# Second feed-forward of an encoder layer, run as a stream of steps inside the rounds of its sparse attention

## Chip, cores and metric

One Trainium2 chip, all 8 of its cores, one program on each: every core has one prompt sequence of 2048 tokens and four sample sequences of 32 tokens, 17 tiles of 128 tokens in all (tile 16 is the sample tile). The cores don't exchange data. The metric is the device time of the slowest core in microseconds (us).

## What is computed

One layer, for prompt and samples alike, cut to what matters:

```python
x = post_norm(x, swiglu(modulate(x, sh1, sc1), f1_gate, f1_up, f1_down), 1.0 + gt1, 0.5, ln1_g, ln1_b)
rq, rk, rv, rg, aq, ak, av, iq, ik, iw = mixer_inputs(modulate(x, sh2, sc2), pos, w_in)
o_ret, o_att = retention(...), dsa_attend(...)
x = post_norm(x, einsum('btm,md->btd', concat([o_ret, o_att]), w_out), 1.0 + gt2, 1.0, ln2_g, ln2_b)
x = post_norm(x, swiglu(modulate(x, sh3, sc3), f2_gate, f2_up, f2_down), 1.0 + gt3, 0.5, ln3_g, ln3_b)

def post_norm(x, out, gate, weight, g, b):
    return layer_norm(ALPHA * x + weight * gate[:, None, :] * out, g, b)
def swiglu(h, w_gate, w_up, w_down):
    return (silu(h @ w_gate) * (h @ w_up)) @ w_down
```

D is 1024, the inner width 2816 (22 chunks of 128). `dsa_attend` scores all admissible keys with a small indexer of eight heads, keeps the 256 best of each query (of 2048, or 2080 for a sample), and attends over them.

## The kernel before, in words

Five engines run in order, each from its own queue, and meet through semaphores: PE (matmul), ACT (ScalarE), DVE (VectorE), POOL (GpSimd) and SP, which issues DMAs. Four stages follow each other. The functions whose names end in `_pe`, `_act` and so on write the queue of one engine.

1. `ffn_stage` with f = 0: tiles in blocks of 6, 6 and 5; for each of 22 chunks gate (L394) and up (L398) into two pairs of PSUM banks, silu on ACT (L443), product on DVE (L462) into H; then the down projection (L412), 22 matmuls for each half of a tile, and `post_dve`, `post_act`, `post_pool` for gate, residual and normalisation. Weights come by DMAs of POOL (L474, L475) that cast them from float32.
2. `mix_stage`: projections, rotary, retention. Tile by tile, 19 us each; PE's line is L620.
3. `core_stage`: the sparse attention. `rounds` runs NT + 3 = 20 rounds. In round r, `s1s` scores the keys for tile SEQ[r], `s1b` searches the threshold of tile SEQ[r - 1], `s2m` turns its mask for tile SEQ[r - 2] and `s2` attends (for the sample tile `s2s`, four parts at r - 2 = 0 to 3), and `rb` does output projection (L1776), residual and normalisation of SEQ[r - 3]. `merged` weaves the parts by their counts of steps, the same way for each engine. The search is a bisection of 18 steps (NIT): DVE counts part of the keys over the threshold (L1324), ACT the rest (L1352), ACT then takes the sign (L1357) and moves the threshold (L1359), for which the next scan waits. Tiles 0 and 1 have no search.
4. X2S is loaded back, and `ffn_stage` with f = 1 is the second feed-forward.

Buffers that matter: G, two PSUM banks for transposes and output projection, freed in turn (`g_free`); W, two pairs of banks for scores; XR, two tiles of residual; SR and HB, which hold the samples' cached keys and values. The merge and the bisection step, in three places:

```python
        x = min(gens, key=lambda x: x[2] / float(x[1]))                        # merged: the part least far along goes next
                        dve.wait_ge(s["thr"], th0[p] + it) if th0[p] + it else None      # s1b_dve, before each scan
                        act.wait_ge(s["bq"], b + 6 + it)                                  # s1b_act, before the sign
```

## Time and profile before

| | us |
|---|---|
| median of 3 runs | 2827.08 (2822.87 to 2965.39) |
| profiled execution, its own time | 2827.84 |
| its span, slowest core (of 2799.3 to 2826.4) | 2826.4 |
| PE busy | 1902.7 (67%) |
| ACT busy | 1159.4 (41%) |
| DVE busy | 1092.9 (39%) |
| POOL busy | 717.2 (25%) |

The shares are means over four stages that differ; the sparse attention runs from about 1184 to 2225 us, the second feed-forward from there to the end. Line numbers in the profile are those of the kernel before; in the changed kernel lines of the sparse attention stand 25 to 30 further down.

### The profile page before, as it was taken

Reading aid. Unit: us, or ns where it says so; the run is one execution under the profiler, and the core shown is the slowest. Engines: PE = TensorE matmul, PEld = TensorE weight load, DVE = VectorE, ACT = ScalarE, POOL = GpSimd, SP = SyncE. Lnnn points to the kernel's source line nnn. Section 1 sums busy time; section 2 is a strip of 40 time slices with the busy share of each in tenths; the row PEclk is TensorE's granted clock in tenths of the full one; section 3 lists DMA queues with packets and bytes.
Section 4 is the critical chain, followed back from the end, with each engine's and each line's share of the span. In section 5 each row is a group of like instructions: output and inputs, shape, how many; then the busy total and the mean of one; then the engine's idle time right before and its main releaser. Section 6 shows DMA issues by size and latency. Waiting matters only on the chain.

```text
span 2826.4 us, 41859 instructions; the slowest of 8 cores (2799.3 to 2826.4 us)
## 1 busy us (share of the span) xinstructions
PE 1902.7 (67%) x13623; PEld 1016.2 (36%) x13623; DVE 1092.9 (39%) x2057; ACT 1159.4 (41%) x2569; POOL 717.2 (25%) x692
## 2 busy tenths in 40 slices
PE   0165999989638999633556454554543459999997
PEld 0132545545214555312332221222222235555453
DVE  0000242331304555334465766666666111322324
ACT  0030131231114555344677677787876311322311
POOL 0001141231514555423232111111111211422413
PEclk9997999999869999765766665665666589999999
DMA  8969717547292242474872101001001696366380
GB/s 195 164 89 135 99 51 103 77 75 90 70 147 79 83 113 76 80 66 49 89 82 39 35 22 42 22 22 42 22 19 36 180 145 87 60 95 93 64 108 38
DMA packets 297083, 224.83 MB, mean 80 GB/s; under 512 B 96470, under 2 KB 258083, under 8 KB 296872
## 3 DMA queue, kind: packets, MB, share of 16 engines
q0 software_dynamic: 250256, 129.27, 36.9%
q1 hardware_dynamic: 46616, 92.88, 9.8%
q8 instruction: 116, 1.90, 0.3%
q14 instruction: 95, 0.78, 0.1%
HBM read 306.87 MB, written 44.50 MB: 124 GB/s over the span
## 4 chain that ended last, share of the span: by engine, by line
PE 48%; DMA 15%; issue 12%; DVE 10%; ACT 10%; POOL 3%; another core or an unknown queue 1%; DVEq 1%; ACTq 0%; SPq 0%; POOLq 0%
PE p_pY L412 11%; PE p_pA L394 10%; PE p_pB L398 10%; PE p_Gr L620 6%; DVE s_M L1324 5%; DMA s_WU<-f2u 4%; DMA s_WC<-w_cond 3%; PE p_G L1776 3%; ACT s_BS L1359 2%; DMA s_WU<-f1u 2%; ACT s_BS L1357 2%; DMA s_X<-xin 2%; DMA s_WR<-w_in 2%; ACT s_xmT L429 1%; ACT s_R L1249 1%
## 5 line engine op out<-in xcount | busy, mean ns | idle before, releaser
L394 PE MATMUL p_pA<-s_xmT,s_WG 128*128 128x512 bf16 (+2 forms) x2112 | 380.0, 324 | 101.7 <-DMA s_WU<-f2u 42.2
L462 DVE TENSOR_TENSOR s_H<-s_S,p_pB 128x512 bf16<-128x512 f32 (+2 forms) x264 | 140.4, 533 | 677.7 <-PE p_pB L398 621.1
L1324 DVE TENSOR_SCALAR_CACHE_REDUCE s_M<-s_I,s_BS 128x1568 bf16<-128x1568 f32 (+14 forms) x270 | 330.1, 1222 | 177.3 <-ACT s_BS L1359 170.3
L443 ACT ACTIVATE s_S<-p_pA 128x512 f32<-128x512 f32 (+2 forms) x264 | 124.6, 473 | 604.9 <-PE p_pA L394 604.9
L398 PE MATMUL p_pB<-s_xmT,s_WU 128*128 128x512 bf16 (+2 forms) x2112 | 370.9, 319 | 0.0
L412 PE MATMUL p_pY<-s_WD,s_H 128*128 128x512 bf16 x1496 | 327.1, 379 | 0.0
L394 PEld LDWEIGHTS p_pA<-s_xmT,s_WG 128*128 128x128 bf16 x2112 | 193.7, 99 | 252.1 <-issue 124.4
L398 PEld LDWEIGHTS p_pB<-s_xmT,s_WU 128*128 128x128 bf16 x2112 | 195.1, 98 | 137.3 <-issue 8.5
L412 PEld LDWEIGHTS p_pY<-s_WD,s_H 128*128 128x128 bf16 x1496 | 146.3, 98 | 170.7
L1249 ACT ACTIVATE s_R<-p_W 128x1024 bf16<-128x1024 f32 (+4 forms) x180 | 158.0, 884 | 36.8 <-PE p_W L1219 21.7
L620 PE MATMUL p_Gr<-s_WA,s_XMr 128*128 128x512 bf16 (+1 forms) x680 | 143.8, 356 | 26.9 <-DMA s_WA<-w_in 16.6
L429 ACT ACTIVATE s_xmT<-p_tp,s_MODT 128x128 bf16<-128x128 f32 (+1 forms) x320 | 109.9, 472 | 116.0 <-PE p_tp L376 116.0
L1352 ACT ACTIVATE s_M<-s_I,s_BS 128x512 bf16<-128x512 f32 (+7 forms) x270 | 147.3, 545 | 19.9 <-POOL s_I L1369 4.8
L1410 PE MATMUL p_O<-s_Vaug,s_E 128*128 128x65 bf16 x1088 | 71.9, 219 | 113.1 <-DVE s_E L1531 69.5
L1204 PE MATMUL p_IA<-s_R,s_DIAG 128*128 128x512 bf16 (+4 forms) x360 | 122.1, 447 | 35.2 <-ACT s_R L1249 17.9
L1474 ACT ACTIVATE s_E<-p_W 128x1024 bf16<-128x1024 f32 (+1 forms) x144 | 138.7, 964 | 11.3 <-PE p_W L1426 11.1
L620 PE MATMUL p_Gr<-s_WR,s_XMr 128*128 128x512 bf16 x544 | 133.0, 389 | 4.3 <-DMA s_WR<-w_in 3.5
L1839 POOL TENSOR_SCALAR s_mv<-s_mv 128x1 f32<-128x1 f32 x17 | 5.1, 299 | 511.2 <-DVE s_mv L1812 511.2
L1110 PE MATMUL p_G<-s_identb,s_M 128*128 128x128 bf16 x152 | 20.3, 304 | 167.0 <-DVE s_M L1329 163.4
L1357 ACT ACTIVATE s_BS<-s_BS 128x1 f32<-128x1 f32 x270 | 79.4, 294 | 116.1 <-DVE s_M L1324 111.4
L474 POOL DMA_DIRECT2D s_WG<-f1g x33 | 29.1, 883 | 340.8 <-PE p_pB L398 315.7
L1359 ACT ACTIVATE s_BS<-s_BS,s_HK 128x1 f32<-128x1 f32 x270 | 104.7, 388 | 25.7 <-ACT s_BS L1357 0.7
(203 smaller groups left out, 2781.8 us busy)
## 6 DMA issues: line engine op xcount, KB each, us to landing
s_WC<-w_cond POOLq DMA_DIRECT2D x9, 2048.0 KB, 23.6
s_WG<-f1g POOLq DMA_DIRECT2D x33, 512.0 KB, 6.0
s_WU<-f1u POOLq DMA_DIRECT2D x33, 512.0 KB, 7.8
s_WG<-f2g POOLq DMA_DIRECT2D x33, 512.0 KB, 6.7
s_WU<-f2u POOLq DMA_DIRECT2D x33, 512.0 KB, 8.5
s_X<-xin SPq DMA_DIRECT2D x17, 512.0 KB, 13.5
xs_scratch<-s_X SPq DMA_DIRECT2D x17, 512.0 KB, 2.6
s_Xm<-xs_scratch SPq DMA_DIRECT2D x17, 512.0 KB, 3.6
```

The source lines that it names most:

```text
L394: i = pe.matmul(a[:, 0:sn], lhsT=WG[slot][:, kc, cc * 128:(cc + 1) * 128], rhs=xmT[:, kc, s0:s0 + sn], start=(kc == 0), stop=(kc == 7))
L398: i = pe.matmul(b[:, 0:sn], lhsT=WU[slot][:, kc, cc * 128:(cc + 1) * 128], rhs=xmT[:, kc, s0:s0 + sn], start=(kc == 0), stop=(kc == 7))
L412: i = pe.matmul(pY[half][:, :], lhsT=H[:, c, li * 128:(li + 1) * 128], rhs=WD[:, c, half * 512:(half + 1) * 512], start=(c == 0), stop=(c ...
L429: i = act.activation(out=xmT[:, kc, li * 128 + c0:li * 128 + c1], in_=tp[half][:, q, c0:c1], func=AF.Identity, scale=MODT[:, jsc * 8 + kc, ...
L462: dve.tensor_tensor(out=H[:, c, s0:s0 + sn], in0=S[mm % 2][:, 0:sn], in1=pB[mm % 2][:, 0:sn], op=ALU.mult).then_inc(s["h"], 1)
L620: i = pe.matmul(G[k][:, 0:n], lhsT=XM[b % 2][:, kc, :], rhs=w[:, kc, c0:c0 + n], start=(kc == 0), stop=(kc == 7))
L1249: act.activation(out=R[v % 3][:, :, 0:n], in_=W[u.w % 2][:, :, 0:n], func=AF.Relu, scale=0.125).then_inc(s["w_sb"], 1)
L1324: dve.tensor_scalar(out=M[:, 0:n1], in0=x[:, 0:n1], scalar1=BS[:, 3:4], scalar2=0.5 * (nk - n1) - TOPK + 0.5, op0=ALU.is_gt, op1=ALU.add, ...
L1352: act.activation(out=M[:, n1:nk], in_=x[:, n1:nk], func=AF.Sign, scale=-1.0, bias=BS[:, 3:4], accum_out=BS[:, 5:6]).then_inc(s["sg"], 1)
L1357: act.activation(out=BS[:, 6:7], in_=BS[:, 5:6], func=AF.Sign, scale=-0.5, bias=BS[:, 4:5]).then_inc(s["sg"], 1)
L1359: act.activation(out=BS[:, 3:4], in_=BS[:, 6:7], func=AF.Identity, scale=HK[:, it + 1:it + 2], bias=BS[:, 3:4]).then_inc(s["thr"], 1)
L1474: act.activation(out=ev, in_=wv, func=AF.Exp, scale=0.125).then_inc(s["w_sb"], 1)
```

## The change

The fourth stage is gone. Its work is done by generators `ff_pe`, `ff_act`, `ff_dve`, `ff_pool` and `ff_sp` inside `core_stage`: in round r, FSTEPS[r] steps of them are merged with the other parts, from round 7 on, when the samples' buffers SR and HB are free to hold the down weights and H. The tiles stand in the order in which `rb` finishes them, in blocks of two (the last has one). A step is half a tile's transposes, one chunk, or half of a down projection's turn (two steps each). A chunk is 8 matmuls for gate and 8 for up, 256 columns each, into the two halves of one G bank; ACT takes tanh(a/2) into S, DVE makes (tanh + 1) times a in S and then the product with up in H (the factor of a half is in the modulation's gate table, 0.25 for 0.5). `ff_sp` loads 1 MB of gate and up weights for two chunks into one of two WGU buffers, from FGS, a scratch in DRAM that POOL fills with bf16 copies in the stage before (22 DMAs, two in each of eleven tiles). POOL does the whole normalisation of `rb` and of the stream (scale and shift was on ACT). XR has one buffer instead of two, I1 has 1024 columns, and SEQ alternates large and small tiles accordingly. The ring for POOL's DMA descriptors is set to 8192 bytes. MTs, Mnew, OTs and OATs lie in WGU0.

```diff
-SEQ = [16, 0, 1, 15, 2, 14, 13, 3, 12, 11, 4, 10, 9, 5, 8, 7, 6]
+SEQ = [16, 0, 15, 1, 14, 2, 13, 3, 12, 4, 11, 5, 10, 6, 9, 7, 8]
...
+    GBS = nc.dram_tensor("gbs_scratch", [128, D], F32).ap()
+    FGS = nc.dram_tensor("fgs_scratch", [11, 128, 4096], BF16).ap()
...
+                    if 2 <= b < 13:
+                        for i, w in enumerate(("f2g", "f2u")):
+                            pool.dma_start(out=FGS[b - 2][:, 2048 * i:2048 * (i + 1)].rearrange("p (kc n) -> p kc n", kc=8),
+                                           in_=A[w].rearrange("(kc p) n -> p kc n", p=128)[:, :, 256 * (b - 2):256 * (b - 1)]
+                                           ).then_inc(s["fs_st"], 16)
...
-            I = [sb(es, "I%d" % i, [128, 2080]) for i in range(2)]
+            I = [sb(es, "I%d" % i, [128, (2080, 1024)[i]]) for i in range(2)]
...
-            XR = [sb(es, "XR%d" % i, [128, D]) for i in range(2)]
+            XR = sb(es, "XR", [128, D])
...
-            HB = sb(es, "HB", [128, 4128], BF16)
+            WD = SR[:, :].rearrange("p (c n) -> p c n", c=NFC)
...
+            HB = sb(es, "HB", [128, NFC * 256], BF16)
+            H = HB[:, :].rearrange("p (c n) -> p c n", c=NFC)
...
+            WGU = [sb(es, "WGU%d" % i, [128, 2, 8, 256], BF16) for i in range(2)]
...
+            xmT = sb(es, "xmT", [128, 8, 256], BF16)
+            S = sb(es, "S", [128, 256])
+            XF = [sb(es, "XF%d" % i, [128, D]) for i in range(2)]
...
+                pool.tensor_scalar(out=XR[:], in0=XR[:], scalar1=m[:, 2:3], scalar2=m[:, 3:4],
+                                   op0=ALU.mult, op1=ALU.add).then_inc(s["rl_x"], 1)
+                pool.wait_ge(s["rl_x"], 4 * k + 2)
+                pool.tensor_tensor(out=XR[:], in0=XR[:], in1=LN["LNG"][:], op=ALU.mult).then_inc(s["rl_x"], 1)
+                pool.wait_ge(s["rl_x"], 4 * k + 3)
+                pool.tensor_tensor(out=XR[:], in0=XR[:], in1=LN["LNB"][:], op=ALU.add).then_inc(s["rl_x"], 1)
...
-                act.wait_ge(s["rl_v"], 6 * k + 6)
-                act.activation(out=XR[k % 2][:], in_=XR[k % 2][:], func=AF.Identity, scale=mv[k % 2][:, 2:3],
-                               bias=mv[k % 2][:, 3:4]).then_inc(s["rl_n"], 1)
```

How many steps a round gets:

```diff
+            ends = list(itertools.accumulate((37 if j else 34) - (6 if len(b) == 1 else 0) for j, b in enumerate(BLOCKS)))
...
+            def most_steps(r):
+                if r <= max(left_in[0], left_in[1], SAMPLE_RB + 3):
+                    return 0
+                lim = [ends[q // 2 - 1] + (2 if q % 2 else -2) for q in range(2, NT) if left_in[q] >= r]
+                return min(lim + [ends[-1] + 4])
...
+            def weight(r):
+                k = [keys_of(SEQ[p]) if 0 <= p < NT else 0 for p in (r, r - 1, r - 2)]
+                return 7.0 * k[0] + 3.2 * k[1] + (19000 if k[1] > 256 else 0) + 7.6 * k[2] + 3000
+            FSTEPS, done = [], 0
+            for r in range(NT + 3):
+                if most_steps(r):
+                    n = round((ends[-1] - done) * weight(r) / sum(weight(x) for x in range(r, NT + 4)))
+                    n = min(n, most_steps(r) - done)
+                else:
+                    n = 0
+                FSTEPS.append(n)
+                done += n
```

PE's part:

```diff
+            def ff_pe(u):
+                fw = 0
+                for j, blk in enumerate(BLOCKS):
+                    nt = 128 * len(blk)
...
+                    def turn(q, half):
+                        if half == 0:
+                            pe.wait_ge(s[xfl[q % 2]], X0[q % 2] + 16 * (q // 2 + 1))
+                        g_free(u)
...
+                            i = pe.transpose(G[u.g % 2][:, k * 128:(k + 1) * 128], XF[q % 2][:, kc * 128:(kc + 1) * 128], identf[:])
+                        i.then_inc(s["gg_ps"], 1)
+                        u.g += 1
...
+                    if j:
+                        yield
+                    for half in range(2):
+                        turn(blk[0], half)
+                        yield
...
+                    for c in range(NFC):
+                        slot = (fw // 2) % 2
+                        if c % 2 == 0:
+                            pe.wait_ge(s[fws[slot]], W0[slot] + 16 * (fw // 4 + 1))
...
+                        g_free(u)
+                        for part in range(2):
+                            for kc in range(8):
+                                i = pe.matmul(G[u.g % 2][:, 256 * part:256 * part + nt],
+                                              lhsT=WGU[slot][:, part, kc, (c % 2) * 128:(c % 2 + 1) * 128], rhs=xmT[:, kc, 0:nt],
+                                              start=(kc == 0), stop=(kc == 7))
+                        i.then_inc(s["gg_ps"], 1)
+                        u.g += 1
...
+                        yield
+                    for li, q in enumerate(blk):
+                        for half in range(2):
+                            yield
+                            g_free(u)
...
+                                if li == 0 and half == 0:
+                                    if c in (0, 20, 21):
+                                        g_done(pe, u.gu[(j, max(c, 19))] - 1)
...
+                                i = pe.matmul(G[u.g % 2][:, :], lhsT=H[:, c, li * 128:(li + 1) * 128], rhs=WD[:, c, half * 512:(half + 1) * 512],
+                                              start=(c == 0), stop=(c == NFC - 1))
+                            i.then_inc(s["gg_ps"], 1)
+                            u.g += 1
+                            u.fd[(q, half)] = u.g
+                            yield
```

ACT's, DVE's and POOL's parts, cut to their work:

```diff
+                    for c in range(NFC):
+                        act.wait_ge(s["gg_ps"], u.g + 1)
+                        if j + c:
+                            g_done(act, u.gu[(j, c - 1) if c else (j - 1, NFC - 1)] - 1)
+                        act.activation(out=S[:, 0:nt], in_=G[u.g % 2][:, 0:nt], func=AF.Tanh, scale=0.5).then_inc(s["th"], 1)
...
+                        yield
...
+                    for c in range(NFC):
...
+                        dve.wait_ge(s["th"], n + 1)
+                        g = G[u.g % 2]
+                        dve.scalar_tensor_tensor(out=S[:, 0:nt], in0=S[:, 0:nt], scalar=1.0, in1=g[:, 0:nt],
+                                                 op0=ALU.add, op1=ALU.mult).then_inc(s["fs"], 1)
+                        dve.wait_ge(s["fs"], n + 1)
+                        dve.tensor_tensor(out=H[:, c, 0:nt], in0=S[:, 0:nt], in1=g[:, 256:256 + nt], op=ALU.mult).then_inc(s[gsb[u.g % 2]], 1)
+                        u.g += 1
+                        u.gu[(j, c)] = u.g
+                        yield
...
+                        for half in range(2):
+                            if li == 1 and half == 0:
+                                stats(blk[0])
+                            yield
...
+                            dve.wait_ge(s["gg_ps"], u.g + 1)
...
+                            dve.tensor_tensor(out=T[:], in0=G[u.g % 2][:, :], in1=GB[:, kd, hs], op=ALU.mult).then_inc(s[gsb[u.g % 2]], 1)
...
+                            dve.scalar_tensor_tensor(out=XF[q % 2][:, hs], in0=XF[q % 2][:, hs], scalar=ALPHA, in1=T[:],
+                                                     op0=ALU.mult, op1=ALU.add).then_inc(s["f_v"], 1)
...
+                    m, x = fmv[q % 2], XF[q % 2]
+                    pool.wait_ge(s["f_v"], 5 * q + 5)
...
+                    pool.tensor_scalar(out=x[:], in0=x[:], scalar1=m[:, 2:3], scalar2=m[:, 3:4], op0=ALU.mult, op1=ALU.add).then_inc(s["f_x"], 1)
...
+                    pool.tensor_tensor(out=x[:], in0=x[:], in1=LN["LNG3"][:], op=ALU.mult).then_inc(s["f_x"], 1)
...
+                    pool.tensor_tensor(out=x[:], in0=x[:], in1=LN["LNB3"][:], op=ALU.add).then_inc(s["f_x"], 1)
```

SP's loads, the merge and what goes:

```diff
+                def store_y(q):
+                    t = tile_of(q)
+                    sp.wait_ge(s["f_x"], 4 * q + 4)
+                    sp.dma_start(out=A["y"][t * 128:(t + 1) * 128, :], in_=XF[q % 2][:]).then_inc(s[fys[q % 2]], 16)
+                    if q + 2 < NT:
+                        sp.wait_ge(s[fys[q % 2]], Y0[q % 2] + 16 * (q // 2 + 1))
+                        load_x(q + 2)
...
+                def load_w(n):
...
+                    if n >= 2:
+                        j, c = (n - 2) // 11, 2 * ((n - 2) % 11) + 1
+                        sp.wait_ge(s["gg_ps"], u.gu[(j, c)])
+                    if n < 11 * len(BLOCKS):
+                        sp.dma_start(out=WGU[n % 2][:].rearrange("p a b n -> p (a b n)"), in_=FGS[n % 11]).then_inc(s[fws[n % 2]], 16)
...
+                def some(n):
+                    for _ in range(n):
+                        try:
+                            next(fgen)
+                        except StopIteration:
+                            return
+                        yield
...
+                    n = FSTEPS[r]
+                    if n:
+                        gens.append((some(n), n))
                     merged(gens)
+                for _ in fgen:
+                    pass
...
+                rounds(u, s1s_pe, s1b_none, s2m_pe, s2_pe, s2s_pe, rb_pe, ff_pe)
...
-    with contextlib.ExitStack() as esC:
-        P["X"] = sb(esC, "X2", [128, NT, D])
-        for t in range(NT):
-            n = NT + t
-            sp.wait_ge(s["x_ld%d" % (n % 4)], 16 * (n // 4))
-            sp.dma_start(out=P["X"][:, t, :], in_=X2S[t * 128:(t + 1) * 128, :]).then_inc(s["x_ld%d" % (n % 4)], 16)
-        ffn_stage(P, 1, "f2g", "f2u", "f2d", 6, 7, 2, "ln3g", "ln3b", A["y"], NT)
```

DVE in round 7, the search of tile 13 (scans of 1344 columns), before. s_M is the scan, s_E the mask on the attention's weights, s_Tr and s_XR the residual of another tile:

```order
L1324 TENSOR_SCALAR s_M,s_BS<-s_I,s_BS 128x1344
L1798 TENSOR_TENSOR s_Tr<-p_G,s_GB 128x512
L1800 SCALAR_TENSOR_TENSOR s_XR<-s_XR,s_Tr 128x512
L1531 TENSOR_TENSOR s_E<-s_E,s_MT 128x1024
L1324 TENSOR_SCALAR s_M,s_BS<-s_I,s_BS 128x1344
L1531 TENSOR_TENSOR s_E<-s_E,s_MT 128x1024
L1324 TENSOR_SCALAR s_M,s_BS<-s_I,s_BS 128x1344
L1531 TENSOR_TENSOR s_E<-s_E,s_MT 128x1024
L1798 TENSOR_TENSOR s_Tr<-p_G,s_GB 128x512
```

and in the changed kernel, where s_S and s_HB are the two passes of a chunk:

```order
L1354 TENSOR_SCALAR s_M,s_BS<-s_I,s_BS 128x1344
L1561 TENSOR_TENSOR s_E<-s_E,s_MT 128x512
L2100 SCALAR_TENSOR_TENSOR s_S<-s_S,p_G 128x256
L2103 TENSOR_TENSOR s_HB<-s_S,p_G 128x256
L1828 TENSOR_TENSOR s_Tr<-p_G,s_GB 128x512
L1830 SCALAR_TENSOR_TENSOR s_XR<-s_XR,s_Tr 128x512
L1354 TENSOR_SCALAR s_M,s_BS<-s_I,s_BS 128x1344
L2100 SCALAR_TENSOR_TENSOR s_S<-s_S,p_G 128x256
L2103 TENSOR_TENSOR s_HB<-s_S,p_G 128x256
L2100 SCALAR_TENSOR_TENSOR s_S<-s_S,p_G 128x256
L2103 TENSOR_TENSOR s_HB<-s_S,p_G 128x256
L1354 TENSOR_SCALAR s_M,s_BS<-s_I,s_BS 128x1344
```

One chunk or two stand between one scan and the next, beside the masks and the residual that stood there before.

ACT in the same search, where it scans 448 columns itself (s_M), before: the sign and the threshold (s_BS), the relu of scores (s_R) and exponentials (s_E):

```order
L1352 ACTIVATE s_M,s_BS<-s_I,s_BS 128x448
L1249 ACTIVATE s_R<-p_W 128x1024
L1474 ACTIVATE s_E<-p_W 128x2x2x256
L1357 ACTIVATE s_BS<-s_BS 128x1
L1359 ACTIVATE s_BS<-s_BS,s_HK 128x1
L1352 ACTIVATE s_M,s_BS<-s_I,s_BS 128x448
L1474 ACTIVATE s_E<-p_W 128x2x2x256
L1357 ACTIVATE s_BS<-s_BS 128x1
```

and in the changed kernel in round 7, with the tanh (s_S):

```order
L2057 ACTIVATE s_S<-p_G 128x256
L1387 ACTIVATE s_BS<-s_BS 128x1
L1389 ACTIVATE s_BS<-s_BS,s_HK 128x1
L1382 ACTIVATE s_M,s_BS<-s_I,s_BS 128x448
L2057 ACTIVATE s_S<-p_G 128x256
L1387 ACTIVATE s_BS<-s_BS 128x1
L1389 ACTIVATE s_BS<-s_BS,s_HK 128x1
L2057 ACTIVATE s_S<-p_G 128x256
L1382 ACTIVATE s_M,s_BS<-s_I,s_BS 128x448
L1387 ACTIVATE s_BS<-s_BS 128x1
L1389 ACTIVATE s_BS<-s_BS,s_HK 128x1
```

A tanh stands ahead of the sign of a step, behind its threshold, or both.

PE after the last round of attention, before: output projection of the last tile (s_WO), then the gate broadcast and the first chunks of the next stage.

```order
L1110 MATMUL p_G<-s_identb,s_OATT 128x128 x4
L1776 MATMUL p_G<-s_WO,s_OR 128x512 x4
L1776 MATMUL p_G<-s_WO,s_OT 128x512 x4
L1776 MATMUL p_G<-s_WO,s_OR 128x512 x4
L1776 MATMUL p_G<-s_WO,s_OT 128x512 x4
L299 MATMUL p_pY<-s_identf,s_MODT 5x128 x8
L305 MATMUL p_pY<-s_T,s_SEL 128x512 x4
L376 MATMUL p_tp<-s_identf,s_X 128x128 x48
L394 MATMUL p_pA<-s_xmT,s_WG 128x512 x8
L398 MATMUL p_pB<-s_xmT,s_WU 128x512 x8
L394 MATMUL p_pA<-s_xmT,s_WG 128x256 x8
```

and in the changed kernel. s_XF is transposed, s_WGU are gate and up weights, s_HB and s_SR are H and the down weights:

```order
L1806 MATMUL p_G<-s_WO,s_OR 128x512 x4
L1806 MATMUL p_G<-s_WO,s_OT 128x512 x4
L1997 MATMUL p_G<-s_xmT,s_WGU 128x256 x80
L1806 MATMUL p_G<-s_WO,s_OR 128x512 x4
L1806 MATMUL p_G<-s_WO,s_OT 128x512 x4
L1997 MATMUL p_G<-s_xmT,s_WGU 128x256 x272
L2015 MATMUL p_G<-s_SR,s_HB 128x512 x88
L1969 MATMUL p_G<-s_identf,s_XF 128x128 x8
L1997 MATMUL p_G<-s_xmT,s_WGU 128x128 x352
L2015 MATMUL p_G<-s_SR,s_HB 128x512 x44
```

Blocks 7 (256 columns) and 8 (128 columns) of the stream stand there, with the last tile's output projection in block 7.

## Rows read from the trace of the kernel before

Each row of windows has busy us (and instructions) of PE, PEld, DVE, ACT and POOL, the granted clock, DMA share and GB/s.

**Rows 1.** The page's part 2: granted TensorE clock in 40 slices of 70.7 us.

```profile
PEclk9997999999869999765766665665666589999999
```

**Rows 2.** Windows by stage: us, busy time of each engine, clock, DMA share, GB/s.

```profile
762.00:1184.00 422.00, 323.94 (x2085) 176.71 (x2085) 184.24 (x396) 179.48 (x399) 191.55 (x207) 0.88 0.41 97
1184.00:2225.00 1041.00, 503.49 (x4938) 246.80 (x4937) 597.90 (x1152) 692.79 (x1536) 206.49 (x199) 0.63 0.29 44
2225.00:2827.00 602.00, 526.71 (x3006) 286.86 (x3004) 155.08 (x251) 142.53 (x316) 155.12 (x137) 0.93 0.60 99
```

**Rows 3.** Windows by rounds of the sparse attention, same columns.

```profile
1303.00:1587.00 284.00, 159.28 (x2043) 86.98 (x2041) 154.68 (x292) 181.88 (x368) 88.77 (x96) 0.66 0.59 69
1587.00:2077.00 490.00, 247.10 (x2079) 114.44 (x2080) 323.63 (x637) 377.64 (x867) 69.51 (x56) 0.64 0.09 30
2077.00:2129.00 52.00, 24.30 (x205) 11.51 (x205) 32.36 (x69) 38.73 (x94) 5.55 (x5) 0.63 0.08 22
2129.00:2175.00 46.00, 16.55 (x160) 9.32 (x161) 29.23 (x63) 30.98 (x83) 5.75 (x4) 0.57 0.09 31
2175.00:2204.00 29.00, 13.02 (x144) 7.20 (x143) 10.27 (x21) 9.92 (x12) 5.75 (x4) 0.68 0.12 41
```

**Rows 4.** Windows of line 1324 alone (DVE, the threshold scan), rounds 7 to 15.

```profile
1587.00:2077.00 490.00, 189.17 (x324) 0.64 0.09 30
```

**Rows 5.** Chain of waits in the first search, 1249 to 1253 us: start, us, what.

```profile
1249.96 1.86 DVE s_M L1324 x2
1251.91 0.30 ACT s_BS L1357
1252.30 0.40 ACT s_BS L1359
1252.81 1.87 DVE s_M L1324 x2
```

**Rows 6.** Groups by form in the second feed-forward: busy, mean ns | idle before.

```profile
L429 ACT ACTIVATE s_xmT<-p_tp,s_MODT 128x128 bf16<-128x128 f32 x128 | 46.2, 469 | 53.6 <-PE p_tp L376 53.6
...
L376 PE MATMUL p_tp<-s_identf,s_X 128*128 128x128 f32 x136 | 24.2, 327 | 4.9 <-ACT s_xmT L429 3.9 <-DMA s_X<-x2s_scratch 1.0
L262 DVE TENSOR_TENSOR s_T<-p_pY,s_GB 128x512 f32<-128x512 f32 x34 | 23.5, 692 | 77.7 <-PE p_pY L412 77.6
...
L462 DVE TENSOR_TENSOR s_H<-s_S,p_pB 128x256 bf16<-128x256 f32 x44 | 18.6, 422 | 45.7 <-PE p_pB L398 45.7
L443 ACT ACTIVATE s_S<-p_pA 128x256 f32<-128x256 f32 x44 | 16.9, 385 | 86.2 <-PE p_pA L394 86.2
```

**Rows 7.** Window of one block's gate and up; chain of the last down projections.

```profile
2474.00:2590.00 116.00, 113.78 (x697) 68.08 (x698) 27.03 (x48) 23.91 (x49) 23.29 (x25) 1.00 0.74 100
...
2762.40 47.50 PE p_pY L412 x220
```

**Rows 8.** Projection stage, 860 to 1150 us: window, and what POOL waits for.

```profile
860.00:1150.00 290.00, 268.09 (x1807) 147.87 (x1805) 161.79 (x349) 147.51 (x319) 153.22 (x164) 0.99 0.28 85
...
POOL s_hve L911 <- DVE s_hmv L833: 83.9, 15, 5.7
```

**Rows 9.** Page, parts 3 and 6: queues and DMA issues, us to landing.

```profile
q0 software_dynamic: 250256, 129.27, 36.9%
q1 hardware_dynamic: 46616, 92.88, 9.8%
...
s_WU<-f2u POOLq DMA_DIRECT2D x33, 512.0 KB, 8.5
...
s_Xm<-xs_scratch SPq DMA_DIRECT2D x17, 512.0 KB, 3.6
...
y<-s_X SPq DMA_DIRECT2D x17, 512.0 KB, 2.6
```

**Rows 10.** Timeline of the gate broadcast; chain, POOL at the end.

```profile
1185.19 7.16 PE L305 MATMUL p_G<-s_I,s_SEL 5*128 5x512 f32 x8 [0.81 <-ACT s_I L311]
...
2818.52 2.35 POOL s_T L286
```

323 lines of the change are left out of this document (265 added, 58 removed).

## Prediction

> **What bounds the kernel now.** I read the page's slices first [rows 1]: TensorE's granted clock is 0.9 to 1.0 at the start and the end and 0.5 to 0.7 in the middle. The table of windows by stage then says where the time is [rows 2]: the projections and retention (762 to 1184 us) and the second feed-forward (2225 to 2827) keep PE busy for 77% and 87% of their time at a clock of 0.88 and 0.93, so these are PE's stages. The sparse attention (1184 to 2225, 1041 us) is not: PE 48%, DVE 57%, ACT 67%, clock 0.63. The same view by rounds [rows 3] shows the nine rounds from 1587 to 2077: 490 us, ACT busy 378, DVE 324, PE 247. They are nine because they hold 324 records of the threshold scan, two each for 9 x 18 scans [rows 4]. The chain of waits shows why no engine is full [rows 5]: scan on DVE 1.86, sign 0.30 and threshold 0.40 on ACT, 2.85 us from scan to scan, eighteen times a tile, each waiting for the last. A round is this ladder, some 54 us, with gaps in all engines. The second feed-forward (602 us) comes after it, alone. So the change offers 602 us of PE work to a stretch where PE has holes, and the question is how much of it fits there.
>
> **How the stream is laid out.** From the program, not from the trace: 324 steps (eight blocks of two tiles, one of one). The table FSTEPS gives rounds 7 to 15 the counts 24, 34, 25, 27, 26, 11, 31, 6, 33, in sum 217; round 16 gets 4, 17 gets 33, 18 gets 4, 19 gets 33, and 33 are left when the rounds are over. So six blocks lie beside the nine rounds 1587 to 2077, one beside the last search, and two (block 7, and block 8 with its single tile) beside almost nothing. Not all 602 us can vanish: two ninths of the work stays exposed, whatever the rest does.
>
> **The sum, part by part**, on the profiled execution's own time: its span 2826.4 us plus 1.4 outside makes 2827.8, and the median of the runs shown is 2827.1, so nothing need be shifted.
>
> (a) *Up to the end of round 6.* FFN1 is untouched. In the projection stage POOL issues two more loads in eleven tiles, 0.88 us each. POOL waits 5.6 us a tile for DVE (83.9 us, 15 times) [rows 8], which hides 1.8. The transfers: queue 0 took 36.9% of 2826 us for 129 MB, 8.1 us per MB, so 4.2 us for half a MB [rows 9]; 22 of them are 93 us over 208, which lifts the DMA share of 0.28 there to 0.72. PE is busy 268 of 290 us there and is fed from SBUF. Bounds 0 and +15; I take 0, the row with PE at 92%. The second gate broadcast now also stands at the head of the attention: 7.2 us of PE and its copies [rows 10], partly under the wait for the index keys. Bounds 0 and +11, I take +5. The new tile order has the same tiles, with one trivial search moved beside a heavy pass; I bound it by -20 and +20 (the 284 us from 1303 to 1587, where DMA is busy 0.59 [rows 3]) and take 0. The second residual buffer is gone, so round 6 with two output projections waits for a store and a load, inside that bound. Sum: 1587 + 5 = 1592 us.
>
> (b) *Rounds 7 to 15.* PE per block at full clock. Downs: 220 matmuls of 512 columns took 47.5 us, 0.216 each [rows 7], 88 of them 19.0. Gate and up: the window 2474 to 2590 holds 352 matmuls of 512 and 352 of 256 in 116 us at clock 1.00; less 352 x 0.216 = 76 leaves 40, or 0.114 for 256 columns. A chunk is 16 of these, 1.8 us, and 22 chunks 40. Transposes 16 x 0.18 (24.2 us for 136 [rows 6]) = 3. Together 62 us a block, 372 for six. The rounds' own PE work is 247 us at clock 0.64, so about 158 at full clock. That is 530 us, already more than 490: **PE becomes the pace**, if its clock rises. It rises, I hold, because at the lower clock this work would be some 990 us in less than that, so PE could have no pauses, and wherever it had few (0.92 busy, 860 to 1150) the rows show 0.99 [rows 8]. Even there PE was not busy all the time: at 92%, 530 becomes 576.
>
> On top of it come two waits that the new order makes. At each block border the next tile needs its buffer: half a pass on DVE and the statistics (0.7 each [rows 6], about 2.8), then POOL, which now does all three passes of the normalisation at 2.35 [rows 10] (7.1) and some small ones (0.8, put at a third of a pass), then the store of y, 2.6, and the load, about 3.6 as for the other load of 512 KB [rows 9]: 17 us, where the order gives it five steps at most, and a step is 1.8 of chunk and 158 / 217 = 0.7 of the rounds' own work, so 12 us. Five short, twice a block, twelve in six blocks: 60 us. And the eviction stands in the step of its own chunk. PE may be one chunk ahead (two banks), so tanh (0.39 [rows 6]) and two DVE passes (0.42 each) lie beside the next chunk, and one chunk fits in the 1.0 us in which DVE waits for the new threshold. A down projection does not: it is 4.75 us for DVE to wait out, of which I count a little under half, 24 x 2.25 = 54. Sum 576 + 60 + 54 = 690 us, against 490 before. DVE comes to 324 + 132 x 0.84 + 24 x 1.4 + 12 x 1.6 = 488 of 690, ACT to 378 + 132 x 0.39 + 12 x 2.9 (a tile's modulation, eight of 46.2 / 128 [rows 6]) = 464, so neither decides. The trace shows neither the tanh nor a pass with a sum inside. Ends for the tanh: 0.30, the sign of one column [rows 5], and 0.47, a modulation record; for a DVE pass 0.42 and 0.69, the pass of 512 columns. I take the rows of 256 columns, 0.39 and 0.42.
>
> (c) *Round 16* 52 + 2 = 54. *Round 17* with 33 steps: PE 33 x 1.7 = 56 and its own 16.6 x 0.57 = 10, over 0.92 = 72, plus two borders, 83 (before 46).
>
> (d) *Round 18*, the last tile's attention with 4 steps: 29 + 1 = 30 [rows 3].
>
> (e) *Block 7.* Alone, PE waits for weights. A slot of 1 MB serves two chunks (3.6 us) and is loaded when they are done. Queue 1 moved 92.9 MB in 9.8% of the span, 3.0 us per MB [rows 9], so about 5.2 with the start. Two slots take turns: (3.6 + 5.2) / 2 = 4.4 us a pair, 11 pairs 48; transposes and modulation 13; downs 19. 80 us, in place of round 19 and of the first part of the old stage.
>
> (f) *Block 8.* Border 8, modulation 3, 11 pairs at 4.4 = 48, downs 9.5, then the end: 1.4 + 1.6 + 8 + 2.6 = 13.6. 82 us.
>
> Sum: 1592 + 690 + 54 + 83 + 30 + 80 + 82 = 2611, plus 1.4: **2612 us**, 215 less than 2827.8 (7.6%). The last 623 us (round 19 and the old stage) become 162; the rounds take back 200 + 2 + 37, round 18 one, the head 5.
>
> **A rule of the skill that speaks against it.** In the window 2474 to 2590 the granted clock is 1.00, and all eight cores run the same dense stage [rows 7]. The Trainium skill, TensorE: Matmul & The Clock Gate, section on the clock gate (Part 1), says that once three cores of a die run dense matmuls a peak-current limit takes the die to 13/16 of the clock, 1.95 GHz. By that rule the 530 us of (b) would be 652 and the kernel about 2760. The trace does not agree: 1.00 there and 0.99 in the projections.
>
> **Rivals.**
> 1. *It fits better.* PE runs ahead far enough that borders and downs cost nothing: rounds 7 to 15 in 576, round 17 in 74. 2612 - 114 - 9 = 2489 us. For it: ACT and DVE have 112 and 166 us of room in 490. Against it: three engines in strict order, each above 80% then.
> 2. *Weights set the pace.* If a slot takes the 8.5 us that a load of f2u takes to land [rows 9], a pair takes (4.6 + 8.5) / 2 = 6.6 instead of 4.6, and 66 pairs add 132 us, less what the borders already wait (half), the tail 22 x 1.6 = 35. 2612 + 66 + 35 = 2713. Against it: these are plain copies of 8 KB rows on the hardware queue, not casts.
> 3. *Slower: the stream is serial.* The place is the step in which PE makes a chunk and ACT and DVE take it. If PE is not a chunk ahead, because its own attention matmuls wait for a mask or a free bank first, every chunk adds 1.8 + 0.39 + 0.84 + 0.15 = 3.2 us to the ladder: 132 x 3.2 + 24 x 6.1 = 568, plus 60 for borders, on 490. That is 1118 instead of 690; round 17 gains 45 more and the tail 2 x 22 x 1.0 = 44. 2612 + 428 + 45 + 44 = 3129 us. It decides (over 2884 us) when somewhat more than half of it holds, that is when (b) is above some 915 us.
> 4. *The clock stays at 1.2 GHz* in the rounds, because the stalls leave PE pauses. (b) is then 372 x 2 + 247 = 991, the tail 2 x 20 more, round 17 +50: 2612 + 301 + 90 = 3003 us. Against it stands that such a PE would have no pauses. With the 13/16 of the rule above it would be some 2760.
>
> **Chances.** Forecast 0.60 (its own range 2540 to 2700), rival 1 0.15, rival 2 0.10, rival 3 0.06, rival 4 0.05 with 0.01 for the rule, 0.04 for a mixture at 2700 to 2800. A measurement of this kernel can tell about 2% from no change, so faster means below 2771 and slower above 2884. Faster: 0.60 + 0.15 + 0.09 + 0.03 = 0.87. Same: 0.06, from the upper ends of rival 2, the rule and the mixture. Slower: 0.07, rivals 3 and 4 where they hold in full. The range of 8 in 10 goes from 2480, rival 1 with the DMA bounds of (a), to 2755, rival 2 with +15 and +20 of (a).
>
> **What would show it.** The end of the search of the tile with 1152 keys at about 2420 us instead of 2174; granted clock above 0.9 and PE busy above 75% between 1590 and 2280; DVE's wait in front of the scan no longer for ACT's threshold alone; PE's waits in front of the transposes of XF at block borders, some 6 us each; a tail of some 190 us after the last scan, in which PE waits for WGU. Wrong would be: clock below 0.8 in the rounds (rival 4); PE idle in front of every chunk for the DVE pass of the chunk before the last (rival 3); a median landing of WGU above 8 us (rival 2); a projection stage longer by over 15 us.

## The result, and the profile after

The changed kernel takes 1.0047 times as long as the kernel before, with a 95% interval from 1.0025 to 1.0069: medians of 2842.95 and 2829.11 us over ten runs each, measured side by side. That is no change at 2%, and on a closer look half a per cent slower. 2612 us was predicted. (Some runs of every eight-core program are disturbed; ratios leave them out, medians don't, so ratios are what is compared below, and where no ratio stands, one or two runs are left and there is no interval.)

The second feed-forward is gone as a stage, as meant. Its time came back in the rounds. From the trace, the end of each search (the line that writes the mask), in us, positions 5 to 16 in the order of tiles. Position 5 is searched in round 6, position 16 in round 17:

```
before 1586.8 1645.8 1701.3 1756.8 1815.4 1868.4 1921.8 1974.8 2026.7 2076.7 2128.9 2174.5
after  1636.8 1739.3 1858.3 1945.3 2033.9 2120.9 2197.6 2298.8 2365.3 2467.1 2528.3 2621.7
```

| stretch | before | predicted | after | missed by |
|---|---|---|---|---|
| to the end of round 6 | 1587 | 1592 | 1637 | 45 |
| rounds 7 to 15 | 490 | 690 | 830 | 140 |
| round 16 | 52 | 54 | 61 | 7 |
| round 17 | 46 | 83 | 93 | 10 |
| the rest | 652 | 192 | 213 | 21 |

First the page's slices of 70.9 us, PE's granted clock, which answer to [rows 1].

```profile
PEclk9997999999769999855675769888897787869697
```

The low stretch is shorter, but from slice 24 on (the rounds with the stream, then the tail) the clock wavers between 0.6 and 0.9. It has none of the long run of 0.9 and more that the old stage had. The windows by stage answer to [rows 2, 3]: first searches, rounds 7 to 15, round 16, round 17, rest.

```profile
core 1: us, PE busy (x) PEld busy (x) DVE busy (x) ACT busy (x) POOL busy (x), PEclk, DMA share, GB/s
1329.00:1637.00 308.00, 162.44 (x2247) 92.00 (x2247) 166.26 (x303) 191.35 (x377) 92.39 (x103) 0.68 0.55 63
1637.00:2467.00 830.00, 583.55 (x4521) 367.86 (x4521) 476.99 (x953) 434.66 (x1090) 162.35 (x141) 0.83 0.40 126
2467.00:2529.00 62.00, 33.33 (x269) 16.25 (x270) 40.62 (x76) 42.26 (x101) 22.08 (x18) 0.65 0.09 31
2529.00:2622.00 93.00, 73.54 (x584) 51.08 (x582) 55.23 (x115) 42.02 (x116) 9.46 (x10) 0.87 0.47 155
2622.00:2835.00 213.00, 128.83 (x1075) 90.36 (x1075) 66.54 (x143) 34.25 (x82) 47.95 (x39) 0.80 0.37 127
```

In rounds 7 to 15 no engine is full: PE 70%, DVE 57%, ACT 52%. PE stands still for 246 us. For what, the view of waits says (us in total, times, longest; same stretch, PE first, then the two engines of the search):

```profile
PE p_G L1969 <- DMA s_XF<-x2s_scratch: 94.6, 9, 20.9
PE p_G L1138 <- DVE s_M L1359: 38.7, 8, 8.8
PE p_O L1440 <- DVE s_OATT L1549: 33.2, 9, 5.7
PE p_G L1997 <- DMA s_WGU<-fgs_scratch: 26.2, 18, 4.0
PE p_W L1247 <- ACT s_R L1277: 16.3, 9, 3.8
PE p_G L1997 <- DVE s_HB L2103: 12.9, 17, 1.8
...
DVE s_S L2100 <- ACT s_S L2057: 121.6, 88, 5.4
ACT s_S L2057 <- PE p_G L1997: 118.7, 79, 5.7
ACT s_BS L1387 <- DVE s_M L1354: 105.7, 86, 6.0
```

Line 1969 holds the transposes of the stream's next tile: up to 20.9 us for a load, nine times. Lines 1138 and 1440 are the attention's own, the mask and the output. Below them stand two new waits of some 120 us on DVE and ACT, for tanh and for the chunk's matmuls. The search itself is held up as well: ACT's wait for the scan ahead of each sign was 47.4 us in the rounds before and is 105.7 now. Its passes did not become longer, since the 324 scan records take 185.06 us, against 189.17 before [rows 4]. The group of the chunk's matmuls in the same stretch (busy, mean ns | idle before):

```profile
L1997 PE MATMUL p_G<-s_xmT,s_WGU 128*128 128x256 bf16 x2112 | 267.2, 286 | 44.0 <-DMA s_WGU<-fgs_scratch 26.2 <-DVE s_HB L2103 12.9 <-ACT s_xmT L2036 3.8
```

At full clock the prediction had 114 ns for one, and 16 a chunk; their records overlap, so 286 is not a rate, but it serves to compare kernels. A third thing stands far from the stream, on POOL from 862 to 1310 us:

```profile
POOL fgs_scratch L912 <- issue: 31.1, 3, 19.0
POOL s_SR L1198 <- issue: 30.7, 4, 11.0
```

POOL waits for nothing that the profile knows, in front of loads that it issues itself. The kernel before has one such wait in this stretch, of 5.9 us.

### The profile page after: what moved, and what is told of

It reads as the page before. It is cut to its first block, busy times and chain, and to the rows that moved or that the text cites. A ratio compares the mean times of both kernels' runs of the same rounds, so it can differ in the third digit from the quotient of the medians.

```text
span 2834.5 us, 44812 instructions; the slowest of 8 cores (2809.6 to 2834.5 us)
## 1 busy us (share of the span) xinstructions
PE 1900.5 (67%) x14679; PEld 1117.3 (39%) x14679; DVE 1185.5 (42%) x2304; ACT 1124.2 (40%) x2600; POOL 731.4 (26%) x716
## 3 DMA queue, kind: packets, MB, share of 16 engines
q1 hardware_dynamic: 61160, 197.75, 20.9%
## 4 chain that ended last, share of the span: by engine, by line
PE 44%; DMA 17%; issue 13%; DVE 9%; POOL 8%; ACT 7%; DVEq 0%; ACTq 0%; SPq 0%; POOLq 0%
PE p_G L1997 8%; PE p_pY L413 5%; PE p_Gr L621 5%; PE p_pA L395 5%; PE p_G L2015 5%; PE p_pB L399 5%; DMA s_WGU<-fgs_scratch 5%; DVE s_M L1354 4%; DMA s_WC<-w_cond 3%; PE p_G L1806 3%; DMA s_WU<-f1u 2%; DMA s_X<-xin 2%; DMA s_XF<-x2s_scratch 2%; PE p_IA L1232 1%; DMA y<-s_XF 1%
## 5 line engine op out<-in xcount | busy, mean ns | idle before, releaser
L1997 PE MATMUL p_G<-s_xmT,s_WGU 128*128 128x256 bf16 (+1 forms) x3168 | 381.4, 281 | 79.5 <-DMA s_WGU<-fgs_scratch 58.6
L1997 PEld LDWEIGHTS p_G<-s_xmT,s_WGU 128*128 128x128 bf16 x3168 | 306.2, 104 | 147.3 <-issue 102.9
L395 PE MATMUL p_pA<-s_xmT,s_WG 128*128 128x512 bf16 (+2 forms) x1056 | 191.1, 325 | 47.4 <-DMA s_WU<-f1u 34.5
L399 PE MATMUL p_pB<-s_xmT,s_WU 128*128 128x512 bf16 (+2 forms) x1056 | 186.1, 319 | 0.0
L2015 PE MATMUL p_G<-s_SR,s_HB 128*128 128x512 bf16 x748 | 171.1, 388 | 0.9 <-DVE s_HB L2103 0.6
L2057 ACT ACTIVATE s_S<-p_G 128x256 f32<-128x256 f32 (+1 forms) x198 | 73.2, 370 | 239.5 <-PE p_G L1997 226.0
L2100 DVE SCALAR_TENSOR_TENSOR s_S<-s_S,p_G 128x256 f32<-128x256 f32 (+1 forms) x198 | 80.1, 405 | 209.6 <-ACT s_S L2057 209.1
L413 PE MATMUL p_pY<-s_WD,s_H 128*128 128x512 bf16 x748 | 163.6, 379 | 0.0
L395 PEld LDWEIGHTS p_pA<-s_xmT,s_WG 128*128 128x128 bf16 x1056 | 97.3, 99 | 122.3 <-issue 58.9
L399 PEld LDWEIGHTS p_pB<-s_xmT,s_WU 128*128 128x128 bf16 x1056 | 97.8, 99 | 69.5 <-issue 5.8
```

Source lines behind the costliest of these rows:

```text
L395: i = pe.matmul(a[:, 0:sn], lhsT=WG[slot][:, kc, cc * 128:(cc + 1) * 128], rhs=xmT[:, kc, s0:s0 + sn], start=(kc == 0), stop=(kc == 7))
L399: i = pe.matmul(b[:, 0:sn], lhsT=WU[slot][:, kc, cc * 128:(cc + 1) * 128], rhs=xmT[:, kc, s0:s0 + sn], start=(kc == 0), stop=(kc == 7))
L413: i = pe.matmul(pY[half][:, :], lhsT=H[:, c, li * 128:(li + 1) * 128], rhs=WD[:, c, half * 512:(half + 1) * 512], start=(c == 0), stop=(c ...
L1997: i = pe.matmul(G[u.g % 2][:, 256 * part:256 * part + nt], lhsT=WGU[slot][:, part, kc, (c % 2) * 128:(c % 2 + 1) * 128], rhs=xmT[:, kc, 0:nt],
L2015: i = pe.matmul(G[u.g % 2][:, :], lhsT=H[:, c, li * 128:(li + 1) * 128], rhs=WD[:, c, half * 512:(half + 1) * 512], start=(c == 0), stop=( ...
```

## The experiments

Eighteen kernels, in the order in which they ran. "Rounds 7 to 15" is always the time from the search's end at position 5 to that at position 14: 490 us before, 830 after. It is read on the slowest core of one profiled run; within a run the eight cores differ by up to 23 us in it, so differences of under 10 us say little.

**e1: the stream behind the rounds.**

```diff
-                if most_steps(r):
+                if False:
```

> The changed kernel with no step of the feed-forward stream in a round: the whole stream (324 steps) runs behind round 19. Theory 1, the loss is in the coupling of the stream with the rounds: rounds 7 to 15 fall from 830 us back to 490 to 520, the last search ends at about 2230 (2175 of before, 27 of the head, some 25 of the first rounds), and the stream by itself takes 550 to 650 us, so 2790 to 2890 in all, about the time of the changed kernel. Rival, the rounds are slow in their new form whatever runs beside them (tile order, buffer of one instead of two, normalisation on GpSimd): rounds 7 to 15 stay above 600 us and the total is above 2930.

Ratio to before 1.1101 [1.1077, 1.1125], some 3146 us. The windows, rounds 7 to 15 and what follows them, and what TensorE and DVE wait for in the latter:

```profile
1647.00:2130.00 483.00, 229.25 (x1807) 102.29 (x1805) 322.22 (x610) 351.34 (x838) 88.32 (x75) 0.63 0.10 31
...
2240.00:3140.00 900.00, 587.39 (x4198) 413.53 (x4196) 258.61 (x541) 135.34 (x366) 137.24 (x118) 0.84 0.44 144
...
PE p_G L1969 <- DMA s_XF<-x2s_scratch: 155.5, 16, 25.3
PE p_G L1997 <- DMA s_WGU<-fgs_scratch: 103.0, 64, 7.2
```

The rounds by themselves take 483 us, as before: the new form of the rounds is harmless, the coupling is not. But the stream alone takes 909 us (2234 to 3143), not 550 to 650 and not the 602 of the old stage. The trace names two waits: 155.5 us at borders, and 103.0 for two weight slots that are loaded only when they are empty. So the rounds do hide much of it: 909 us of stream cost 2835 - 2234 = 601. And the PE account can be read off: the nine rounds alone have 229 us of PE work and 254 of pauses. With the stream it is 584 and 246. 354 us of work made them 347 longer, as if nothing had been hidden.

**e2 to e4: what the head lost.** All three start from the kernel before. e2 changes SEQ alone. e3 and e4 keep the old order and add the casts; e4 cuts the descriptor memory too:

```diff
+                    if 2 <= b < 13:
+                        for i, w in enumerate(("f2g", "f2u")):
+                            pool.dma_start(out=FGS[b - 2][:, 2048 * i:2048 * (i + 1)]...
...
-    nc = bass.Bass("TRN2", target_bir_lowering=False)
+    nc = bass.Bass("TRN2", target_bir_lowering=False, dynamic_dma_scratch_size=8192)
```

> The kernel before with the new order of tiles alone. If the order of tiles is part of the loss (round 6 of the changed kernel ended 23 us later, beyond what the head had lost), this takes 20 to 60 us longer than before: 2850 to 2890. If the order is harmless, as the prediction had it (0 with a bound of 20), 2829 with 8 on either side.

> The kernel before with the 22 cast transfers of the second feed-forward's weights added to the mixing stage, their result read by nobody; the ring of descriptors at its full size. The search of round 0 ended 27 us later in the changed kernel. Theory, the casts alone cost it: 2829 plus 20 to 27. Rival, the smaller ring makes GpSimd stand in issuing: here 2829 plus 0 to 8, and the next run the 20 to 27. Third, neither (second gate at the head of the core stage, broadcasts): both within 8 of before.

> As the run before this one, with the descriptor memory cut to 8192 bytes as in the changed kernel. Theory, the casts alone: the same as the run before, 2829 plus 20 to 27. Rival, the ring: longer than the run before by 15 to 25 us, with stretches of up to 19 us in which GpSimd stands at the issue of a cast. The smaller ring also holds for both feed-forwards' weight loads, so by that rival it may cost more than the head's 27.

Measured: order 1.0066 [1.0044, 1.0087], with position 5 at 1597.0 (10 us later). Casts 1.0000 [0.9990, 1.0011], position 5 at 1587.6. Casts with the small ring 1.0176 [1.0158, 1.0195], position 5 at 1637.3, 50 us later. POOL in e4, from 862 to 1310 us and from 1340 to 1640:

```profile
POOL fgs_scratch L911 <- issue: 33.7, 3, 19.3
...
POOL s_SR L1185 <- issue: 16.1, 4, 6.1
POOL s_HB L1185 <- issue: 13.0, 3, 6.5
```

In e3, with the full memory, the first of these rows reads 3.7 us in one piece and the others are missing. So the transfers are free, as predicted, and the order is not quite (a bound of 20 was given; it takes 19 in all). What cost 50 us is a number in the call that creates the program: with half the descriptor memory POOL stands in front of its own issues, in the projections and again at seven loads of the samples' cached keys and values. The Trainium skill, DMA: Bandwidth & Descriptors, section on SWDGE, HWDGE and iDMA, has GpSimd write its descriptors into rings in SBUF; SBUF — State Buffer, section on SBUF's size, puts what is reserved for them at 16 KiB a partition. By that the rows agree with a ring that is full at 8192 bytes and is not at its full size.

**e5 and e6: is it the eviction, or PE's work?** e5 evicts a chunk one step later (or ahead of the second use of the two banks behind it); e6 leaves out the second half of the sum over the model dimension in each chunk.

```diff
-                        act.wait_ge(s["gg_ps"], u.g + 1)
-                        act.activation(out=S[:, 0:nt], in_=G[u.g % 2][:, 0:nt], ...
+                        u.flush()
+                        def evict(g, j=j, c=c, nt=nt): ...
+                        u.later = (u.g, evict)
```

```diff
-                            for kc in range(8):
+                            for kc in range(4):
```

> The changed kernel, only that ScalarE and VectorE evict a chunk of gate and up in the next step of the stream (or ahead of the second use of the two banks behind it) and not in its own. Theory 2, the eviction in the same step ties the search's two engines to TensorE: in rounds 7 to 15 VectorE stood 122 us for tanh and ScalarE 119 us for a chunk's matmuls; with a step between, most of both goes, the nine rounds fall from 830 to 740 us or less and the total to 2730 to 2770. Rival, TensorE's own work paces these rounds (584 of 830 us busy, granted clock 0.83): the waits change their names only, total 2843 with 15 on either side.

> The changed kernel with 8 of a chunk's 16 matmuls left out (the sum runs over the first half of the model dimension only, so the feed-forward's hidden values are of half the input). It takes half of 381 us of busy time off TensorE, 127 us of it in rounds 7 to 15. If TensorE's work paces the rounds: they fall from 830 to about 700 us, the total to 2650 to 2690. If the steps' order and evictions pace them (theory 2) or the border of a block (theory 1): 30 to 60 us less in those rounds, total 2740 to 2800.

e5: 1.0119 [1.0066, 1.0171], rounds 7 to 15 839 us. e6: 0.9874 [0.9845, 0.9902], rounds 791 us. What PE and ACT wait for in e5:

```profile
PE p_G L2012 <- DVE s_HB L2127: 42.4, 41, 3.0
...
ACT s_R L1292 <- PE p_W L1262: 76.0, 39, 7.2
ACT s_S L2075 <- PE p_G L2012: 41.1, 33, 3.7
```

ACT's wait for the chunk went from 119 to 41 us, but it now waits 76 us (was 38) at the next thing that it needs from PE, and PE waits 42 (was 13) for its bank. The waits changed their names, and the cure of theory 2 gained nothing. It is no clean test of the theory, since with two banks a later eviction also frees the bank later. And e6, which leaves out half of each sum, takes 91 us of busy time off PE and only 39 off the rounds, so PE's work alone doesn't pace them either:

```profile
L1997 PE MATMUL p_G<-s_xmT,s_WGU 128*128 128x256 bf16 x1056 | 165.0, 312 | 80.6 <-DVE s_HB L2103 39.3 <-DMA s_WGU<-fgs_scratch 36.4 <-ACT s_xmT L2036 4.2
...
1649.00:2440.00 791.00, 492.47 (x3465) 270.31 (x3465) 478.46 (x954) 433.55 (x1090) 162.84 (x142) 0.78 0.41 132
```

**e7: the full ring in the changed kernel.** The 8 KB come from the four normalisation vectors.

```diff
-            LN = {n: sb(es, n, [128, D]) for n in ("LNG", "LNB", "LNG3", "LNB3")}
+            LN = {n: sb(es, n, [128, D], BF16) for n in ("LNG", "LNB", "LNG3", "LNB3")}
-dynamic_dma_scratch_size=8192
```

> The changed kernel with the descriptor memory back at its full size; the 8 KB a partition come from the four normalisation vectors, held in bf16. In the kernel before, the smaller ring cost 30 us at the head and 19 in the rounds with samples, 51 in all. Theory 3, the same holds here: search of round 6 ends at about 1595 in place of 1637, total 2843 less 40 to 50, so 2793 to 2803. Rival, the stream takes up the slack (its tiles come earlier but it is bound elsewhere): less than 15 us gained at the end.

0.9853 [0.9830, 0.9877], 2788 us: by the ratios 55 us better than the changed kernel, a little more than the 40 to 50 forecast. Position 5 is at 1598.4, so 38 of its 50 us were the ring and the rest about the order's 10. Rounds 7 to 15 stay at 824. POOL's wait for issue in front of the casts is down to 2.5 us.

**e8 and e9: the border of a block.** Three buffers for the stream's tiles, then four, with the load ahead of the store:

```diff
-            XF = [sb(es, "XF%d" % i, [128, D]) for i in range(2)]
+            XF = [sb(es, "XF%d" % i, [128, D]) for i in range(4)]
...
                             if li == 1 and half == 1:
+                                if blk[0] + 3 < NT:
+                                    load_next(blk[0] + 3)
                                 store_y(blk[0])
```

> The changed kernel with a third buffer for the stream's tiles: the next tile is loaded 3 steps ahead of its transposes, into a buffer whose y has long been stored; the space comes from normalisation vectors in bf16. Theory 1, the border of a block is a serial chain (normalisation, store, load, transposes) at which TensorE stands and everything queued behind it: TensorE's waits for XF, 95 us in rounds 7 to 15 and 30 in the tail, go and 60 to 110 us of them come off the total: 2735 to 2785. Rival, they are hidden by or replaced with other waits: within 20 of 2843.

> The changed kernel with four buffers for the stream's tiles, so that both tiles of the next block are loaded ahead of the normalisation of this one (with three, the second still stood behind it: five waits of up to 20 us were left). Small ring as in the changed kernel. Theory 1, the border: TensorE's waits for XF in rounds 7 to 15 fall from 95 us to under 10 and the nine rounds from 830 to 730 to 760; the tail loses 20 to 30 us more; total 2843 less 90 to 125, 2718 to 2753. Rival, the time comes back as waits of TensorE elsewhere: above 2800.

With three, PE still waited 50 us, since the second tile's load stood behind the first tile's store in SP's queue (rounds 802 us; two runs of 2819 and 2822 us, where 2735 to 2785 was forecast). With four, two waits are left, of which the one at the stream's start is 20.9 of 23.2 us. The rows of e8, then of e9:

```profile
PE p_G L1968 <- DMA s_XF<-x2s_scratch: 49.9, 5, 20.1
```

```profile
1649.00:2428.00 779.00, 576.88 (x4505) 363.75 (x4505) 470.69 (x949) 433.16 (x1090) 157.61 (x139) 0.87 0.42 135
...
PE p_G L1139 <- DVE s_M L1360: 40.7, 10, 9.5
PE p_O L1441 <- DVE s_OATT L1550: 35.7, 9, 5.7
...
PE p_G L1969 <- DMA s_XF<-x2s_scratch: 23.2, 2, 20.9
```

e9: 0.9866 [0.9849, 0.9883], 1.8% or 51 us better than the changed kernel. The border is real, but of the 71 us of wait that went, 52 came off the rounds and no more: the forecast of 90 to 125 was too high. (Some 3 of the 52 may be due to another thing: the step limit that goes with four buffers leaves 22 downs in these rounds instead of 23.)

**e10 to e12: both, and two more tries.** e10 adds 12288 bytes of ring to e9 (the gates in bf16 pay for it). e11 is e10 with the eviction of e5. e12 is e10 with

```diff
+                        if FSTEPS[r] > 3:
+                            for _ in range(3):
+                                next(fgen)
                         merged([(s2m(r - 2, u), 1)])
```

> As the run before this one, with 12288 bytes of descriptor memory in place of 8192 (4 KB from the gates, held in bf16). If the ring's price (56 us between 8192 and the full size) depends on whether a pair of casts fits, 12288 gives back most of it: 40 to 55 us less than the run before, so about 2690 in all, clearly below the kernel before (2829). If it goes by size in proportion: 20 to 30 us less.

> As the second run of this set, with chunks evicted a step later. With the borders' waits gone, theory 2 has another chance: if TensorE is held by evictions now, 20 to 60 us less than that run; if TensorE's work adds to the rounds and is not held by evictions, within 12 us of it (the delay alone on the changed kernel gave 1.007 of its time, with banks freed later: DVE's s_HB waits rose from 13 to 42 us).

> As the second run of this set, with three of a round's stream steps put ahead of the mask's transposes, where TensorE stood 39 us in rounds 7 to 15 for the end of the search and 33 for the attention output. Theory 4, the stream's work adds to the rounds since TensorE's own idle time lies in waits at fixed places of its queue: steps placed at such a wait cost nothing, so 20 to 45 us less than that run. Rival, the search's end is put off by the evictions in VectorE's queue by as much: within 10 us of it.

e10: 0.9705 [0.9678, 0.9732], clearly faster than the kernel before, and by the ratios 46 us better than e9, as forecast for a price that depends on whether the casts fit (40 to 55; by size in proportion it would have been 20 to 30). 12288 bytes do what the full size did: position 5 at 1592.9. e11 has one run to go by, 2766 us, 26 longer than e10's profiled run (rounds 799 against 781), so neither of its forecasts came true. e12: 0.9730 [0.9681, 0.9778], no gain, rounds 7 to 15 806 instead of 781, where 20 to 45 us less was forecast. Its wait for the mask fell from 40.2 to 7.0 us, and PE waited for relu (26.0, was 15.2), weights (39.4, was 29.3) and the modulated tiles (37.1, was 29.5) instead. Theories 2 and 4 failed in the same way: a wait that is taken away at one place of a queue shows up at the next.

**e13 to e15: two by two.** e10 with half of the matmuls (the edit of e6), with an eviction of one pass (no tanh, no product with the gate: the hidden value is the up part times entries of the modulation table), and with both.

```diff
-                        act.activation(out=S[:, 0:nt], in_=G[u.g % 2][:, 0:nt], func=AF.Tanh, ...
-                        dve.scalar_tensor_tensor(out=S[:, 0:nt], in0=S[:, 0:nt], scalar=1.0, in1=g[:, 0:nt], ...
-                        dve.tensor_tensor(out=H[:, c, 0:nt], in0=S[:, 0:nt], in1=g[:, 256:256 + nt], ...
+                        dve.tensor_tensor(out=H[:, c, 0:nt], in0=MODT[:].rearrange("p a b -> p (a b)")[:, 0:nt], in1=g[:, 256:256 + nt], ...
```

> The second run of the third set (four buffers, 12288 bytes; its rounds 7 to 15 took 781 us) with 8 of a chunk's 16 matmuls left out, as before on the changed kernel. TensorE's busy time in these rounds falls by 90 to 125 us. Theory A, TensorE's queue alone sets them now that the borders are gone: 781 to between 660 and 690. Theory B, TensorE's queue and the queues of VectorE and ScalarE set them in turn, in lock step: as before about 40 us, to about 740.

> The same kernel with a chunk's eviction cut to one VectorE pass: tanh and the product with the gate are left out, the hidden value is the up part times a constant. It takes some 55 us off VectorE, 50 off ScalarE and a handover between engines off each chunk, in rounds 7 to 15. Theory A: 781 us within 15. Theory B: 30 to 70 us less, since each step holds matmuls, tanh, two passes and a search step one behind the other.

> Both cuts together: 8 of 16 matmuls and one pass per chunk. Theory A: as with the half matmuls alone, within 15 us. Theory B, lock step: more than the two cuts give one by one, 781 to between 600 and 660 (the rounds without any stream took 483).

The windows of rounds 7 to 15: e10 itself, then e13, e14 and e15 (with what PE waits for most in e15).

```profile
1593.00:2374.00 781.00, 584.39 (x4502) 365.68 (x4503) 469.96 (x948) 433.33 (x1090) 157.51 (x139) 0.86 0.42 134
```

```profile
1591.00:2342.00 751.00, 496.48 (x3443) 270.89 (x3443) 473.99 (x949) 432.54 (x1090) 157.67 (x140) 0.80 0.43 139
```

```profile
1597.00:2345.00 748.00, 555.12 (x4447) 359.52 (x4499) 419.68 (x816) 393.80 (x958) 156.98 (x139) 0.88 0.43 139
```

```profile
1588.00:2296.00 708.00, 480.28 (x3443) 267.18 (x3442) 416.11 (x816) 393.49 (x958) 157.40 (x139) 0.82 0.46 147
...
PE p_G L1997 <- DMA s_WGU<-fgs_scratch: 76.2, 37, 8.2
```

30, 33 and 72 us off. e13 and e14 have one run each to go by (2692 and 2712 us), e15 has 0.9363 [0.9336, 0.9391]. Theory A (PE's queue alone) expected 90 to 120, 0, and 90 to 120: it has fallen. Theory B is right in kind, since both cuts count, each with about a third of the busy time that it takes away (88 us of PE; 50 of DVE and 40 of ACT). That the two together give more than one by one is not shown: by the medians of the eight cores the gains are 39, 32 and 76 us, and the cores of a run differ by up to 19. In size it was too bold (708, not 600 to 660), and in e15 the weights' loads begin to hold PE (76 us), so that corner is not pure.

**e16: the first load.**

```diff
                 pool.wait_ge(s["gg_ps"], u.g)
+                for i in range(2):
+                    pool.wait_ge(s[fws[i]], W0[i] + 16)
```

> The second run of the third set, whole, with the four cast loads of the down weights (5.6 MB) held until the stream's first two weight slots have landed. In that run they went out together with the stream's first tiles, whose landing took 17 us in place of 4 and at which TensorE stood 20 us. If that is contention for the DMA engines: round 7 ends 10 to 20 us earlier, total 2725 to 2740, ratio to the kernel before 0.963 to 0.968. Rival, other waits of that round take its place: the same as that run within 5 us (2740 to 2748).

The stream's first tiles (DMA view of 1585 to 1620: KB, us to landing), in e10 and in e16:

```profile
s_XF<-x2s_scratch SPq DMA_DIRECT2D x2, 512.0 KB, 17.2
```

```profile
s_XF<-x2s_scratch SPq DMA_DIRECT2D x2, 512.0 KB, 5.9
...
PE p_G L1969 <- DMA s_XF<-x2s_scratch: 9.7, 1, 9.7
```

It was contention with the casts, and it ended: round 7 took 95.6 us instead of 103.1 (3 us less by the medians of the cores; 10 to 20 was forecast). But rounds 7 to 15 together took 783. Ratio 0.9670 [0.9642, 0.9699], whose interval overlaps with e10's: the local effect is shown, a gain at the end is not.

**e17 and e18: the down projections.** On e16: every second of a down's 22 matmuls left out; then, whole, DVE's eviction of a down one step later.

```diff
                             for c in range(NFC):
+                                if c % 2:
+                                    continue
```

```diff
-                            dve.wait_ge(s["gg_ps"], u.g + 1)
-                            dve.tensor_tensor(out=T[:], in0=G[u.g % 2][:, :], in1=GB[:, kd, hs], ...
+                            def evict(b, q=q, half=half, kd=kd): ...
+                            u.later = (u.g, evict)
```

> The kernel with four buffers, 12288 bytes and the held down weights (its rounds 7 to 15 took 783 us), with every second of a down projection's 22 matmuls left out (the sum runs over half of the hidden values). In these rounds 22 or 23 downs of 4.9 us stand in one step each; VectorE waited 58 us for them with search steps queued behind. Theory, long steps cost their full length: half of 118 us busy comes off, 783 to between 720 and 735. Rival, the rounds take up a long step while other engines go on: 783 to 760 or more.

> The same kernel, whole, with VectorE's eviction of a down projection moved to the next step, so that the search's scan of the same step doesn't stand behind it. If VectorE's 58 us of waiting for the downs is what lengthens the search: rounds 7 to 15 lose 30 to 50 us and the total is 2690 to 2715. Rival, TensorE's 4.9 us is passed on by the next thing that waits for it (as with the chunks): within 12 us of 2737.

Rounds 7 to 15 of e17 and DVE's wait for the downs there; the same of e18. In e16 that wait was 58.3 us in 18 pieces.

```profile
1613.00:2350.00 737.00, 518.04 (x4211) 341.58 (x4255) 475.52 (x948) 432.21 (x1090) 157.27 (x139) 0.86 0.43 141
...
DVE s_Tr L2120 <- PE p_G L2017: 13.1, 9, 3.1
```

```profile
1611.00:2374.00 763.00, 579.54 (x4492) 365.22 (x4493) 474.46 (x947) 432.72 (x1090) 156.97 (x140) 0.87 0.42 136
...
DVE s_Tr L2137 <- PE p_G L2030: 26.4, 10, 4.4
```

e17 (one run to go by, 2686 us): 46 us off the rounds for 66 us less of busy PE, 39 by the medians of the cores. So a down costs some 0.6 to 0.7 of its length, a chunk's matmuls a third to under a half of theirs. e18: 0.9570 [0.9536, 0.9603], the fastest kernel here that computes the whole layer; rounds 762 instead of 783, where 30 to 50 less was forecast. Its chip was slower: the kernel before took 2849 us beside it, 2826 beside e16, and position 5 came at 1611 instead of 1591 with the same code up to there. So the ratios decide, a gain of 1.0% over e16, and not the medians (2731 and 2737 us). Evicting later pays for the 4.9 us steps, where it did nothing for the 1.8 us ones.

## Why the prediction was wrong

- *No gain instead of 7.6%.* The table above holds 223 of the 231 us that it missed by (the profiled run was 2836, the median 2843), and 185 of them are in two places.
- *(a), the head: +5 forecast, +50 measured.* The step that failed is the list of what changes there. The casts were worked out (0, with POOL's waits as cover) and cost 0. The tile order lay within its bound of 20. The smaller descriptor memory, a word in the diff's first hunk, got no price at all: 38 us of these 50, and 55 us of the whole. Between "POOL issues two more loads, 0.88 us each" and the 19 us for which it stood lies the halved memory, whose price no row of the trace before shows, and it should have had a bound from both sides.
- *(b), rounds 7 to 15: 690 forecast, 830 measured.* 576 forecast as PE's pace and 584 busy look alike by luck. The work was 530 at full clock in the sum, and 584 at the measured clock of 0.83 make some 485 (an estimate, scaled as the prediction did), so the work was smaller and the clock lower than forecast. What failed is the step "at 92%, 530 becomes 576": the share of a stage in which PE runs alone was carried over to one in which it must meet a search. The nine rounds alone have 254 us of PE pauses (e1), at fixed places of its queue: for the mask, for the attention's output, for relu. The changed kernel's 246 us of pauses less the 95 at borders are still 152, of which 26 are waits for weights, and the sum had 46 for them (from 530 to 576).
- *Its border term: 60 forecast, 95 of waiting.* The mechanism was right (normalisation, store, load, transposes) and its size was not. There were nine waits, 10.5 us on average and up to 20.9, where twelve of 5 were put. Four buffers took 71 us of it away and 52 us off the rounds.
- *Its down term: 54 forecast.* DVE did wait 58 us. e18, which evicts later, took 21 us off the rounds (14 by the medians of the cores), so a part of it at least does lengthen them.
- *The clock: above 0.9 forecast, 0.83 measured.* It moved with the pauses in most of the kernels: 0.87 where the border waits are gone (e9), 0.78 where PE has less to do (e6). Part of what e6 takes off comes back as slower matmuls: the mean of one is 312 ns against 286.
- *Rival 3*, the serial stream, was nearer in kind than the forecast, since the steps do add to the ladder, but not in size (1118 us for these rounds, 830 measured, 690 forecast), and its place was wrong. It was put at chunks for which PE is not one ahead, and would have been cured by a later eviction. e5 and e11 show no such cure. Rival 2 (weights) is 26 us of waiting in these rounds, with loads that landed in 5.6 us and not in 8.5, and rival 4 holds in part, as the clock was between its 0.5 and the forecast.
- *Rounds 16 and 17 and the tail: 38 us over.* The tail is 21 of them; its two border waits are 30.3 us together, where (f) had 8 for one and (e) 13 with the transposes and the modulation.
- *The rule of 13/16* of the Trainium skill (TensorE: Matmul & The Clock Gate, Part 1), which the prediction cites, can't be told from these rows: 0.83 is near to it, but it is a mean over slices from 0.6 to 0.9, and the dense projections (862 to 1152 us) ran at 0.97 in this kernel too, where the rule would have 0.81.
- *What stays open.* Why a third of a chunk's matmuls and a third of its eviction time count, and not some other share. The 781 us with nearly all border waits gone are 298 more than the rounds alone. The cuts account for 30, 33 and 46 of them. The doubling of each would suggest some 60, 66 and 92, which is an extrapolation and was not run. So the head's 38 us of descriptor memory and the border's 52 are shown by taking them away; for the other 90 or so of the 140 in these rounds, e1 shows that they come from the coupling, and what in it makes them is argued.

## What to carry to other kernels

Idle time of an engine in a stage that is bound elsewhere is not by itself room for work. Here it stood as waits at fixed places of an in-order queue, and steps moved to one of them (e12) gained nothing. The 354 us of work that were added made these rounds longer by 347, until waits were taken away one by one. So price a merged stream by adding it to what is there, then argue each microsecond off. Look at every line of a diff that frees memory, since half of the descriptor memory, which paid for the new buffers here, cost 55 us, more than the 42 that the stream gained when it was given back (e7). And with tiles that pass through a chain of store and load, count buffers so that the next block's loads stand ahead of this block's stores.

## What the runs showed of the hardware

- POOL stands in front of its own DMA issues, up to 19 us at a time, when its descriptor memory is 8192 bytes. In front of the casts these waits are 31.1 us in three pieces; at 12288 bytes (e10) there is one, of 6.7 us, and at full size (e7) one of 2.5.
- DVE is held up by POOL in passes that read two operands from SBUF. In the changed kernel the 25 passes of line 2120 with no long POOL pass beside them took 0.69 us each; of the nine that met one, seven took 0.84 to 1.73. The 34 passes of line 2118, with one operand in PSUM, took 0.68 or 0.69 with and without. The same instruction of line 2120 in the changed kernel, alone and beside POOL's pass over the vectors (start, us):

```profile
1761.83 0.69 DVE L2120 SCALAR_TENSOR_TENSOR s_XF<-s_XF,s_Tr 128x512 f32<-128x512 f32 x1
...
1767.98 2.36 POOL L2143 TENSOR_TENSOR s_XF<-s_XF,s_LNG 128x1024 f32<-128x1024 f32 x1 [0.44 <-POOL s_XF L2141]
...
1769.15 1.73 DVE L2120 SCALAR_TENSOR_TENSOR s_XF<-s_XF,s_Tr 128x512 f32<-128x512 f32 x1
```

  The Trainium skill, SBUF — State Buffer, section on who interferes with whom, says that a VectorE instruction with two SBUF inputs contends with a GpSimd instruction that reads SBUF. By that rule the row agrees: 1.73 us against 0.69.
- Loads of 512 KB that leave together with 5.6 MB of casts took 17.2 us to land, and 5.9 when the casts were held (e10, e16).
